# One-hot expert selectors laid out in token pairs, with the three gate parts in one VectorE operation

**Profile.** How to read it: one execution, slowest core, us unless ns; L and a number is a source line. 1 busy time by engine, 2 the same in 40 slices (tenths; PEclk the granted TensorE clock), 3 DMA queues, 4 the chain that set the end, 5 groups by cost and what they waited for, 6 DMA issues and landing times.

```text
span 1292.7 us, 22881 instructions
## 1 busy us (share of the span) xinstructions
PE 1125.5 (87%) x7526; PEld 963.3 (75%) x7526; DVE 841.7 (65%) x1136; ACT 530.8 (41%) x1057; POOL 771.3 (60%) x519
## 2 busy tenths in 40 slices
PE   7399999999999989888888887778778778899997
PEld 6166888848999989888888886556556556788885
DVE  1014333220899930699999998999999999544443
ACT  2025324222767767433333333333233233455554
POOL 0000000001799998788888877666566566799996
PEclk9698999999999999989899988888888788999999
DMA  9763231311355545433434343333332232456553
GB/s 295 186 235 131 77 93 44 131 39 59 114 165 176 163 162 178 135 129 127 130 114 143 116 130 108 106 127 98 97 130 97 97 130 97 148 194 194 189 189 125
DMA packets 59556, 174.52 MB, mean 135 GB/s; under 512 B 5007, under 2 KB 19504, under 8 KB 59528
## 3 DMA queue, kind: packets, MB, share of 16 engines
q1 hardware_dynamic: 58408, 170.99, 40.2%
q0 software_dynamic: 1120, 3.15, 1.4%
HBM read 171.50 MB, written 2.62 MB: 135 GB/s over the span
## 4 chain that ended last, share of the span: by engine, by line
issue 35%; PE 31%; DVE 23%; POOL 7%; DVEq 2%; ACT 1%; DMA 0%; POOLq 0%; ACTq 0%
PE ps L962 31%; DVE B L893 10%; POOL lo L392 7%; DVE A L888 6%; DVE marks L889 5%; DVE wl L907 1%; ACT wh L593 0%; DVE big L901 0%; PE ps L965 0%; DMA x_early<-x 0%; DVEq L907 0%; DVEq L893 0%; DVEq L901 0%; ACT big L638 0%; DVEq L937 0%
## 5 line engine op out<-in xcount | busy, mean ns | idle before, releaser
L392 POOL TENSOR_TENSOR lo<-raw,hi 128x512 fp32r<-128x512 f32 x512 | 768.4, 1516 | 461.3 <-ACT hi L562 449.4
L562 ACT CAST hi<-raw 128x512 fp32r<-128x512 f32 x512 | 317.5, 621 | 510.4 <-PE ps L962 509.1
L962 PE MATMUL ps<-xh,hi 128*128 128x256 f32 x1024 | 300.6, 294 | 11.5 <-POOL lo L392 9.5
L962 PE MATMUL ps<-xl,hi 128*128 128x256 f32 x1024 | 295.4, 288 | 0.0
L962 PE MATMUL ps<-xh,lo 128*128 128x256 f32 x1024 | 294.7, 288 | 0.0
L962 PE MATMUL ps<-hi,wh 128*128 128x512 f32 x512 | 218.2, 426 | 64.5 <-DVE wl L907 64.5
L893 DVE TENSOR_TENSOR B<-marks,g_part 128x512 bf16<-128x512 bf16 x192 | 245.7, 1332 | 7.5
L962 PEld LDWEIGHTS ps<-xh,hi 128*128 128x128 f32 x1024 | 203.0, 198 | 14.2 <-POOL lo L392 12.8
L962 PE MATMUL ps<-lo,wh 128*128 128x512 f32 x512 | 211.1, 412 | 0.0
L962 PE MATMUL ps<-hi,wl 128*128 128x512 f32 x512 | 211.0, 412 | 0.0
L962 PEld LDWEIGHTS ps<-xl,hi 128*128 128x128 f32 x1024 | 202.8, 198 | 0.0
(11 more groups left out here) (191 smaller groups left out, 880.6 us busy)
## 6 DMA issues: line engine op xcount, KB each, us to landing
raw<-u_t SPq DMA_DIRECT2D x128, 512.0 KB, 3.5
raw<-v_t SPq DMA_DIRECT2D x128, 512.0 KB, 3.5
big<-w_in SPq DMA_DIRECT2D x10, 1024.0 KB, 5.7
area<-w_out SPq DMA_DIRECT2D x1, 4096.0 KB, 13.2
big<-w_query SPq DMA_DIRECT2D x1, 4096.0 KB, 12.8
big<-w_in SPq DMA_DIRECT2D x1, 2784.0 KB, 44.9
big<-w_in SPq DMA_DIRECT2D x1, 2048.0 KB, 18.6
area<-w1k SPq DMA_DIRECT2D x1, 2048.0 KB, 50.9
```

The costliest lines, as they stand in the source:

```text
L392: nc.gpsimd.tensor_tensor(lo[:, b:b + KH * P], raw[:, a:a + KH * P], as_f32(hi[:, b:b + KH * P]), ALU.subtract).then_inc(lo_ready, 1)
L562: nc.scalar.copy(hi[:, b:b + KH * P], raw[:, a:a + KH * P]).then_inc(hi_ready, 1)
L962: return nc.tensor.matmul(o, lhsT, rhs, start=start, stop=stop, **kw)
```

**Starting point.**

- median of 3 runs: 1294.8 us (1292.7 to 1296.26)
- profiled execution, span: 1292.7 us
- PE busy / PEld busy: 1125.5 us (87%) / 963.3 us (75%)
- DVE busy: 841.7 us (65%), 1136 instructions
- ACT busy: 530.8 us (41%)
- POOL busy: 771.3 us (60%)
- mean granted TensorE clock: 0.936

**Task.**

```
def peer_ffn(xn, w_query, sub_keys, u, v):
    xt = xn.reshape(T, D)
    q = (xt @ w_query).reshape(T, H, 2, PEER_KEY_DIM // 2)
    s = jnp.einsum('thpd,hpkd->thpk', q, sub_keys)
    s_top, i_top = lax.top_k(s, K)                # 2 x 16 of 128 keys, 8 heads
    cand = s_top[:, :, 0, :, None] + s_top[:, :, 1, None, :]
    best, pick = lax.top_k(cand.reshape(T, H, K * K), K)
    expert = ...                                  # i_top[0] * 128 + i_top[1]
    g = jax.nn.softmax(best, axis=-1)
    a = gelu(einsum('chkd,cd->chk', u[expert], x))
    y = einsum('chk,chkd->cd', g * a, v[expert])
```

**Modification.** The one-hots of two neighbouring tokens are interleaved. `iotaB` holds each index twice in a row; `A`, `marks` and `B` have the token pair as their innermost axis (2 elements, step 1), and the operand with the token's number or gate is read as a pair of step 1 that is repeated 128 or 64 times. The gate parts lie together in `gp_` as (pair, part, 2), and one instruction of 1536 elements writes all three parts of `B`, in place of three of 512. PE then reads a token's columns of `A` and `B` with a step of 2 elements. The setup has one copy more. Waits and their order are the same, but that the increment of `ab_ready` is on the one instruction. POOL's part is not touched.

```
--- before.py
+++ after.py
@@ -47,6 +47,7 @@
 DIST = T + P - 1
 RING = 4
 TB = 8
+PAIR = 2
 HALF = NK // 2
 KEEP = P + NK + TOPK + 2 * KT
 EARLY = 4 * LP + 3 + NT * ROPE + NT * NC + H + 2 * P + 2 * DH + T
@@ -213,16 +214,18 @@
 
         bf16 = mybir.dt.bfloat16
         A_ = sb("A", [P, 2 * TB * NK], bf16)
-        B_ = [sb(f"B{n}", [P, 2 * TB * HALF], bf16) for n in range(3)]
+        B_ = sb("B", [P, 2 * 3 * TB * HALF], bf16)
         wh, wl = sb("wh", [P, 2 * T], f32r), sb("wl", [P, 2 * T], f32r)
         marks = sb("marks", [P, TB * HALF], bf16)
         gT, g_rest, g_rest2 = (sb(n, [P, T]) for n in ("gT", "g_rest", "g_rest2"))
         i1T, i2T = sb("i1T", [P, T], bf16), sb("i2T", [P, T], bf16)
-        gp = [sb(f"g_part{n}", [P, T], bf16) for n in range(3)]
-        iotaB = sb("iotaB", [P, NK], bf16)
+        gp_ = sb("g_part", [P, 3 * T], bf16)
+        iotaB = sb("iotaB", [P, NK * PAIR], bf16)
         xh, xl = sb("xh", [P, KT * T], f32r), sb("xl", [P, KT * T], f32r)
-        A = [part(A_, s * TB * NK, TB, NK) for s in range(2)]
-        B = [[part(b, s * TB * HALF, TB, HALF) for b in B_] for s in range(2)]
+        A = [part(A_, s * TB * NK, TB // PAIR, NK, PAIR) for s in range(2)]
+        B = [part(B_, s * 3 * TB * HALF, TB // PAIR * 3, HALF, PAIR) for s in range(2)]
+        gp = part(gp_, 0, T // PAIR, 3, PAIR)
+        iota2 = part(iotaB, 0, NK, PAIR)
         as_f32 = lambda ap: ap.bitcast(fp32)
 
         rev_dram = nc.dram_tensor("bias_by_distance", [H, P, DIST], fp32, kind="Internal")
@@ -871,27 +874,32 @@
 
             bigT = part(big, 0, NK, T).rearrange("p c t -> p t c")
             dve.wait_ge(pT_ready, 1)
-            vec.tensor_copy(iotaB[:, :], iotaS)
-            link(vec.tensor_copy(gp[0][:, :], gT[:, :]))
-            link(vec.tensor_tensor(g_rest[:, :], gT[:, :], gp[0][:, :], ALU.subtract))
-            link(vec.tensor_copy(gp[1][:, :], g_rest[:, :]))
-            link(vec.tensor_tensor(g_rest2[:, :], g_rest[:, :], gp[1][:, :], ALU.subtract))
-            link(vec.tensor_copy(gp[2][:, :], g_rest2[:, :]))
+            pairs = lambda z: z.rearrange("p (a b) -> p a b", b=PAIR)
+            for j in range(PAIR):
+                vec.tensor_copy(iota2[:, :, j], iotaS)
+            link(vec.tensor_copy(gp[:, :, 0], pairs(gT[:, :])))
+            link(vec.tensor_tensor(pairs(g_rest[:, :]), pairs(gT[:, :]), gp[:, :, 0], ALU.subtract))
+            link(vec.tensor_copy(gp[:, :, 1], pairs(g_rest[:, :])))
+            link(vec.tensor_tensor(pairs(g_rest2[:, :]), pairs(g_rest[:, :]), gp[:, :, 1], ALU.subtract))
+            link(vec.tensor_copy(gp[:, :, 2], pairs(g_rest2[:, :])))
 
             def spread_picks(it, s, half):
 
                 n = it * UNROLL + s
-                tok = ds(n * TB, TB)
-                a, b = A[s % 2], part(marks, 0, TB, HALF)
+                tok, b = ds(n * TB, TB), part(marks, 0, TB // PAIR, HALF, PAIR)
+                first = pairs(i1T[:, tok]).unsqueeze(2).to_broadcast([P, TB // PAIR, NK, PAIR])
+                second = pairs(i2T[:, tok]).unsqueeze(2).to_broadcast([P, TB // PAIR, HALF, PAIR])
                 if not (half == 0 and isinstance(it, int) and it == 0 and s == 0):
                     dve.wait_ge(ab_ready, n + half * STEPS)
-                vec.tensor_tensor(a, spread(iotaB[:, :], TB), bcast(i1T[:, tok], NK), ALU.is_equal)
-                vec.tensor_tensor(b, spread(iotaB[:, half * HALF:(half + 1) * HALF], TB),
-                                  bcast(i2T[:, tok], HALF), ALU.is_equal).then_inc(b_marked, 1)
+                vec.tensor_tensor(A[s % 2], spread(iota2, TB // PAIR), first, ALU.is_equal)
+                vec.tensor_tensor(b, spread(iota2[:, half * HALF:(half + 1) * HALF], TB // PAIR), second,
+                                  ALU.is_equal).then_inc(b_marked, 1)
                 dve.wait_ge(b_marked, n + (half * STEPS + 1))
-                for m in range(3):
-                    last = vec.tensor_tensor(B[s % 2][m], b, bcast(gp[m][:, tok], HALF), ALU.mult)
-                last.then_inc(ab_ready, 1)
+                b = part(marks, 0, TB // PAIR, HALF * PAIR)
+                g = gp_[:, ds(n * (3 * TB), 3 * TB)].rearrange("p (a b) -> p a b", b=PAIR)
+                vec.tensor_tensor(B[s % 2], b.unsqueeze(2).to_broadcast([P, TB // PAIR, 3, HALF * PAIR]),
+                                  g.unsqueeze(2).to_broadcast([P, TB // PAIR * 3, HALF, PAIR]),
+                                  ALU.mult).then_inc(ab_ready, 1)
 
             def weigh(it, s, half):
 
@@ -1240,8 +1248,9 @@
                     pe.wait_ge(w_done, n + (half * STEPS - 1))
                 for t in range(TB):
                     o = ps[2 + s % 2][:, t * HALF:(t + 1) * HALF]
+                    a, j = divmod(t, PAIR)
                     for m in range(3):
-                        last = mm(o, A[s % 2][:, t], B[s % 2][m][:, t], start=m == 0, stop=m == 2)
+                        last = mm(o, A[s % 2][:, a, :, j], B[s % 2][:, a * 3 + m, :, j], start=m == 0, stop=m == 2)
                 last.then_inc(g_done, 1)
 
             def expert_outputs(it, s):
```

**Effect.** The kernel now needs 10.2% less time.

The changed kernel takes 1163.6 us in the median of 4 runs (1163.0 to 1164.0), the kernel before took 1293.8 beside it: a ratio of 0.8985 (95% interval 0.8961 to 0.9009), 130 us or 10.1% less. The forecast was 1190, with a range from 1150 to 1248.

A forecast was written before the change was run, and what follows sets the result against it. DVE, with its waits for POOL, was taken to bound both step stretches. Savings of 36 and 67 us plus 3 outside, less 1 for setup, made 105 us: 1190 us for the median, range 1150 to 1248.

The forecast's parts named there:

- The bound: Both stretches with steps: DVE with its waits for POOL's operations sets the pace; PE loses 1.5 and 3.3 us a step.
- Two elements a cycle: DVE's A, marks and B run at double rate with pairs innermost; group 2.03 us in place of 3.76.
- not packed: Rival: DVE stays at one element a cycle, only joining the B's helps, 18 to 37 us, 1267; chance 0.10.
- First stretch: The u tiles with steps: 6.9 us a step in place of 8.06, saving 36 us.
- Waits kept as they were: DVE's waits for POOL stay at 2.9 us a step in the first stretch and 3.25 in the second.
- DVE 85 to 95% busy: Sign in the changed profile: DVE's busy time in the step stretches falls to 85 to 95% of shorter stretches.
- Second stretch: The v tiles with steps: 7.5 us a step in place of 9.65, saving 67 us.
- the gain turns into waits: Rival: shorter DVE operations meet POOL as often, late lo or wl stalls PE; steps 7.4 and 8.6, 1240; chance 0.13.
- Edges: Outside the two windows: two further steps give some 3 us, the longer setup costs 1 us.
- PE's batch: PE's 24 matmuls on A and B, operands read 4 bytes apart: no extra cost, batch still 0.87 us.
- The slower rival: PE's weights two elements apart load slowly and unhidden, 217 ns a matmul, batch 5.2 us, 1422; chance 0.04.
- Layout: Rival: packed, but DVE reads the repeated pair slowly; steps 7.45 and 8.8, 1248, or some 1236 by the skill; chance 0.07.

The follow-up runs named there:

- the two kernels with one unpacked B: The kernel before with its three B operations joined, 1275.1 us; the changed kernel with index and gate operands as fp32 copies, 1282.3 us.

**Why the prediction was right, and where its sizes were off.**

- **The bound.** DVE with its waits for POOL bound both stretches: shown by the kernel before with POOL's reads gone, which runs at PE's pace without any change on DVE. But I charged the 1.5 and 3.3 us a step that PE lost to waiting alone. The waits of the earlier trace rows are 35.6/31 = 1.1 and 62.1/31 = 2.0 us; most of the rest is slower matmuls at the granted clock of 0.92 and 0.86, and it came back with the waits.
- **Two elements a cycle.** A 0.67 us (forecast 0.68), marks 0.40 (0.42), B 0.96 (0.95). The choice between the bounds was right. What the Trainium skill ("Vector Engine (DVE) Microarchitecture Reference", section 5.1) says of two elements is said of a whole operand of two elements per partition; that rows of two inside a longer operand run at the double rate is what A, marks and B show here. By the measured rate the rival "not packed" falls, and its price was about right: 1275 and 1282 measured in two ways for it, 1267 forecast.
- **First stretch.** 6.60 us for a forecast of 6.9: 9 us of the 26 that the forecast missed. The 0.3 us for two queues that meet isn't there; POOL is busy 169.5/29 = 5.85 us a step, not 6.6. I had counted all of DVE's packed reading against it.
- **Waits kept as they were.** DVE is busy 4.64 us a step in the first stretch, quiet work 3.26, so waits are 1.4 and not 2.9. That was the largest error of a term, and it cost the forecast nothing, because PE bounds this stretch with either value; the sign "DVE 85 to 95% busy" failed by it (70%). In the second stretch DVE is busy 208.0/30 = 6.93, quiet 4.07, waits 2.9 for a forecast of 3.25, and here keeping them was nearly right.
- **Second stretch.** 7.37 for 7.5, 4 us. What I named as late next, lo on POOL, is not: it was ready in all 16 waits. During the steps PE waits for lo only in the first stretch of the two kernels with one unpacked B, 21 and 15 us. That wl is late, by DVE's meetings with POOL, was part of the rival "the gain turns into waits"; it took 1.0 us a step over PE's 6.34 and not 2.3. The forecast came near with the wrong tile named.
- **Edges.** The remaining 12 to 13 us are the term that was mis-sized most in the sum: I put 3 us less 1 on everything outside the windows, and it was some 14. I had counted a step there like any other. The first and last steps have one tile, so PE's pace is 3.6 to 3.7 us and not 6.5, while they took 5.2, 8.7 and 7.7 us before: 10.6 us in three steps. Most of that is waiting for B and not clock: the waits before these last two batches were 4.89 and 3.97 us, and in the step of 7.7 us the granted clock was 0.99.
- **PE's batch.** 0.90 us for 0.87: 31 ns a matmul for 29. Taking 0 was right, but no row had it for bf16, and at 8 bytes it would have been wrong. The slower rival has its mechanism: at 16 bytes a matmul takes 123 ns, close to the 130 given as the point from which it decides, and that kernel is slower than before, by 2.5% in its one run (at a granted clock of 0.88 and 0.91). It comes from the moving operand, though, and not from the weights, on which I had set it.
- **Layout.** The repeated pair is read at full rate: A takes 671, 671 and 669 ns with groups of two, four and eight values, that is runs of one, two and four words. The rule of the Trainium skill that ports want runs of two adjacent words ("Vector Engine (DVE) Microarchitecture Reference", section 5.2) shows no effect for a word that is repeated. (The 1236 of that estimate was off in itself: 1.0 us more a step gives 1231 by the sum used beside it.)

**What to carry to other kernels.**

Where GpSimd reads SBUF all the time, a VectorE operation with two SBUF inputs costs its own time plus up to one GpSimd operation, and GpSimd pays for the meeting too (its four operations took 7.9 us beside long ones, 5.9 beside short ones). Shortening such operations helps both. Having fewer of them did not lessen the waits of a step by itself (2.7 to 3.1 us with seven, five or four); it helped where they stood between what the next engine waits for. For the double rate of two-input VectorE work, turn a broadcast along the innermost axis into a broadcast one axis out, over pairs of bf16 values, and keep every operand at 2 bytes; then look at who reads the result, because TensorE's moving operand took a step of 4 bytes at 31 ns for 29 and paid double at 8. Two edits that each run into a bound the other removes can bring together more than their sum (here 1.6% and 6.5% alone, 10.1% together). And when DVE sets the pace, look for steps in which the other engine has less to do than usual: three such steps held 10.6 us here.

**What the runs showed that I had not expected.**

The moving operand's cost doubles from 31 to 62 to 123 ns for 64 columns as its step goes from 4 to 8 to 16 bytes, while a step of 8 bytes in the weights adds 3 ns a matmul (the load itself takes 116 ns in place of 97). An 8-column subtraction on POOL takes 0.45 us in the median, up to 1.05, when it starts while VectorE is in a two-input operation (142 cases), and 0.20 otherwise. Writing 504 columns on POOL (0.52 us each) lengthens no two-input operation of VectorE in 224 that overlap with one. And unpacked two-input operations on VectorE, of up to 1.76 us quiet, stretched POOL's four subtractions from 5.0 us to 7.9.
